# Two rows of cached attention ahead of the prompt's heads, and an explicit list of value homes

## The edit

Rows 0 and 1 are scored ahead of head 0, rows 2 to 5 beside heads 1 to 4, row 6 beside head 6, and row 7 behind the last head. The prompt's values are formed earlier and in other banks of PSUM, the scores of head 0 later. Where `out_begin(0)` lay between the last row's turn and its sum, it now lies ahead of the turn, and `out_begin(1)` ahead of the sum. The values have 10 homes and a written list of which load goes where. The first three key loads follow all panels of the query projection, where they lay between them. The other engines' orders follow suit.

```diff
-V_SLOTS = 12
-HEAD_SLOTS = 6
+V_SLOTS = 10
+HEAD_SLOTS = 4
+ROW_AT = {1: 2, 2: 3, 3: 4, 4: 5, 6: 6}
...
-        VAL_HOME = []
-        for u in range(GROUPS * PAGES):
-            home = u % 10
-            if home < 2 and u >= 2 * 10:
-                home += 10
-            VAL_HOME.append(home)
+        VAL_HOME = [0, 1, 3, 4, 2, 5, 0, 1, 3, 4, 6, 0, 1, 2, 5, 7,
+                    3, 4, 6, 8, 9, 2, 5, 7, 3, 4, 6, 8, 2, 5, 7, 9]
...
-            if u == 2:
+            if uses_before(u) == 0 and home == 2:
                 eng.wait_ge(q_done, HEADS)
-            if u == 3:
+            if uses_before(u) == 0 and home in (3, 4):
                 eng.wait_ge(w_lo_done, ODD_OUT + 2)
-            if u == 5:
+            if uses_before(u) == 0 and home == 5:
...
-            load_matrix(ODD_UQ, d["w_uq"], 0, 6)
-            load_keys(sp, 0)
-            load_matrix(ODD_UQ, d["w_uq"], 6, 7)
-            load_keys(sp, 1)
-            load_matrix(ODD_UQ, d["w_uq"], 7)
-            load_keys(sp, 2)
+            load_matrix(ODD_UQ, d["w_uq"])
+            for u in range(3):
+                load_keys(sp, u)
...
-                pe.wait_ge(kf_done, HEADS + 1)
-                if j >= 2:
-                    pe.wait_ge(vm_done, j - 1)
+                if j == 0:
+                    pe.wait_ge(acc_read, ODD_OUT)
+                if j == 3:
+                    pe.wait_ge(vm_done, 1)
                 for c in range(KT):
-                    last = pe.matmul(ps[:, 4 + j % 2, :], ckv[:, c, j * P:(j + 1) * P], w_uv[:, c, :],
+                    last = pe.matmul(ps[:, j % 3, :], ckv[:, c, j * P:(j + 1) * P], w_uv[:, c, :],
...
                 for h in range(HEADS):
+                    r = ROW_AT.get(h)
                     mla_turn(h, 0)
                     if h + 1 < HEADS:
                         mla_score(h + 1, 0, 1)
                     mla_turn(h, 1)
-                    if h == 0:
-                        turn_new_probs()
                     if h + 1 < HEADS:
                         mla_score(h + 1, 1)
                     mla_turn(h, 2)
-                    if h == 0:
-                        new_values()
-                    if h:
-                        turn_row(h - 1)
-                    score_row(h)
-                    if h:
-                        value_row(h - 1)
+                    if r is not None:
+                        turn_row(r - 1)
+                        score_row(r)
+                        value_row(r - 1)
                     mla_values(h)
-                    if h == ROWS + 1:
+                    if r == ROWS + 1:
                         turn_latents(0)
+                turn_row(ALL_ROWS - 2)
+                score_row(ALL_ROWS - 1)
+                value_row(ALL_ROWS - 2)
+                out_begin(0)
                 turn_row(ALL_ROWS - 1)
-                out_begin(0)
+                out_begin(1)
                 value_row(ALL_ROWS - 1)
-                out_begin(1)
                 turn_latents(1)
...
-                mla_score(0)
+                mla_values_of(0)
                 absorb_turn()
-                for j in range(BLOCKS):
-                    mla_values_of(j)
+                mla_values_of(1)
+                mla_values_of(2)
                 turn_new()
                 score_new()
+                score_row(0)
+                mla_values_of(3)
+                turn_new_probs()
+                mla_score(0)
+                new_values()
+                turn_row(0)
+                score_row(1)
+                value_row(0)
                 attend()
...
@@ scalar engine, ahead of the heads @@
+                for j in range(3):
+                    values_of(j)
+                act.wait_ge(new_turned, 1)
+                act.activation(ckv_new[:], ps[0:NS, 6, 0:KV_LORA], ACT.Copy).then_inc(new_copied, 1)
+                act.wait_ge(new_max, 1)
+                for g in range(GROUPS):
+                    act.activation(p_n[:, g, :], s_new[:, g, :], ACT.Exp, bias=s_nmx[:, g, 0:1], scale=MLA_SCALE,
+                                   accum_out=s_sum[:, g, 0:1]).then_inc(new_exp, 1)
+                row_exp(0)
+                values_of(3)
+                act.wait_ge(new_turned, 2)
+                act.wait_ge(w_lo_done, ODD_OUT + 2)
+                act.activation(p_st2[:].rearrange("p g r -> p (g r)"), ps[0:NS, 7, 0:GROUPS * P], ACT.Copy).then_inc(new_copied, 1)
+                exps(0)
+                row_copy(0)
+                row_exp(1)
...
@@ vector engine @@
                 new_maxima()
+                row_maximum(0)
+                mla_maxima(0)
+                new_add()
                 mla_normalise(0)
+                row_maximum(1)
+                row_add(0)
                 for h in range(HEADS):
+                    row = ROW_AT.get(h)
                     if h + 1 < HEADS:
                         mla_maxima(h + 1)
-                    if h == 0:
-                        new_add()
-                    if h + 1 < HEADS:
                         mla_normalise(h + 1)
-                    row_maximum(h)
+                    if row is not None:
+                        row_maximum(row)
                     mla_lower(h)
-                    if h:
-                        row_add(h - 1)
-                    if h == ROWS + 1:
+                    if row is not None:
+                        row_add(row - 1)
+                    if row == ROWS + 1:
                         sample_latents(0)
+                row_maximum(ALL_ROWS - 1)
+                row_add(ALL_ROWS - 2)
```

More of the change, by code:

```diff
@@ L823, in mla_score @@
                     pe.wait_ge(q_done, HEADS)
+                    pe.wait_ge(vm_done, BLOCKS)
                 for k in range(first, end):
@@ L913, in score_row @@
                 else:
-                    pe.wait_ge(vm_done, BLOCKS)
+                    pe.wait_ge(kf_done, HEADS + 1)
                 for j in range(3):
@@ L1213, in values_of @@
                     act.wait_ge(vm_ready, j + 1)
-                    act.activation(v_mla[:, j, :], ps[:, 4 + j % 2, :], ACT.Copy).then_inc(vm_done, 1)
+                    act.activation(v_mla[:, j, :], ps[:, j % 3, :], ACT.Copy).then_inc(vm_done, 1)
                 def exps(h):
@@ L1221, in exps @@
                                        bias=nmx[:, i:i + 1], scale=MLA_SCALE, accum_out=sm[:, i:i + 1]).then_inc(mla_exp, 1)
[L1222 to L1230, removed]
                 def row_copy(r):
@@ L1245, in row_exp @@
                         act.wait_ge(s_turned, r)
+                    else:
+                        act.wait_ge(w_lo_done, ODD_OUT + 2)
                     act.activation(s_al[:, g, c:c + 1], s_m[:, g, c - 1:c], ACT.Exp, bias=s_nmx[:, g, c:c + 1], scale=MLA_SCALE)
@@ L1257, in odd @@
                            .then_inc(mla_copied, 1)
[L1258 to L1261, removed]
                     if h + 1 < HEADS:
                         exps(h + 1)
-                    if h:
-                        row_copy(h - 1)
+                    if row is not None:
+                        row_copy(row - 1)
                     r = VD * (h % 2)
                     mix_upper(mix_hi[r:r + VD, CT + h // 2, 0:SEQ], ps[r:r + VD, 4, :], mla_out, h + 1)
-                    row_exp(h)
+                    if row is not None:
+                        row_exp(row)
+                row_copy(ALL_ROWS - 2)
+                row_exp(ALL_ROWS - 1)
                 row_copy(ALL_ROWS - 1)
@@ L1709, in odd @@
                     dve.tensor_copy(qt[:, g, :], ps[:, 6 + g, 0:KV_LORA]).then_inc(absorb_copied, 1)
-                mla_maxima(0)
                 dve.wait_ge(qa_ready, 1)
```

## The program it belongs to

```python
def mla_sample_attend(q_abs, q_pe, ckv, k_pe, pool_ckv, pool_kpe, page_table):
    past_ckv = pool_ckv[page_table].reshape(bd, past, c)      # 8 x 2048 x 256
    past_kpe = pool_kpe[page_table].reshape(bd, past, ROPE_DIM)
    kc = jnp.concatenate([past_ckv, ckv], axis=1)
    kp = jnp.concatenate([past_kpe, k_pe], axis=1)
    sc = mla_scores(q_abs, q_pe, kc, kp)
    sc = jnp.where(kpos[None, :] <= qpos[:, None], sc, NEG)
    p = jax.nn.softmax(sc, axis=-1)
    return jnp.einsum('bhqj,bjc->bqhc', p.astype(kc.dtype), kc)

def mla_prompt_attend(q_abs, q_pe, ckv, k_pe):   # blocks of 128 queries, causal, 8 heads
    ...
```

## Where the time went without the edit

| | |
|---|---|
| median of three runs | 2235.59 us |
| the profiled execution's own time | 2234.23 us |
| its span | 2232.6 us |
| TensorE busy | 2152.0 us (96%) |
| VectorE busy | 1033.2 us (46%) |
| ScalarE busy | 707.5 us (32%) |
| keys, loads x size | 128 x 144.0 KB, SyncE queue |
| values, loads x size | 128 x 128.0 KB, GpSimd queue |

### One profiled run, no edit

The page is one execution under the profiler, slowest core; times in us unless marked ns, Lnnn a source line. Parts: engine busy times, 40 slices in busy tenths (PEclk is TensorE's granted clock), DMA queues, the critical chain, the costliest instruction groups (busy, mean ns, idle before and its releaser), DMA issues.

```text
span 2232.6 us, 41359 instructions
## 1 busy us (share of the span) xinstructions
PE 2152.0 (96%) x16632; PEld 2057.4 (92%) x16632; DVE 1033.2 (46%) x1301; ACT 707.5 (32%) x910; POOL 275.4 (12%) x285
## 2 busy tenths in 40 slices
PE   7999999999899999999999999999987799999997
PEld 7999999997799999999999999999843599999997
DVE  5442444555564424445443344556743364433444
ACT  5431222323444412223541222222243234412221
POOL 1001001300140000013000000403135330000003
PEclk9999999996899999999999999999999999999999
DMA  3235223231032322222222223322459522222221
GB/s 129 85 102 130 85 85 100 89 104 33 20 107 91 101 76 81 94 96 74 85 94 89 82 85 106 100 97 81 124 167 276 162 85 90 99 85 78 92 97 66
DMA packets 68853, 218.62 MB, mean 98 GB/s; under 512 B 10669, under 2 KB 23021, under 8 KB 68688
## 3 DMA queue, kind: packets, MB, share of 16 engines
q1 hardware_dynamic: 59440, 192.70, 26.2%
q0 software_dynamic: 9328, 24.75, 4.3%
HBM read 212.65 MB, written 5.78 MB: 98 GB/s over the span
## 4 chain that ended last, share of the span: by engine, by line
PE 88%; DVE 4%; DMA 3%; SPq 2%; ACT 2%; issue 1%; DVEq 0%; ACTq 0%
PE ps L598 83%; DMA keys<-pool_kt 1%; SPq L486 1%; DMA raw<-down 1%; DVE rinv L1315 1%; SPq L469 1%; PE ps L921 1%; DVE w_lo L1305 1%; ACT prob L1123 1%; PE ps L687 0%; PE ps L686 0%; PE ps L713 0%; ACT w_hi L1056 0%; PE ps L609 0%; PE ps L815 0%
## 5 line engine op out<-in xcount | busy, mean ns | idle before, releaser
L598 PE MATMUL ps<-hx_hi,w_hi 128*128 128x272 f32 x3376 | 702.4, 289 | 16.9 <-DVE hx_lo L1326 13.6
L1056 ACT ACTIVATE w_hi<-raw 128x1024 fp32r<-128x1024 f32 (+2 forms) x299 | 335.9, 1123 | 1186.0 <-PE ps L598 1147.1
L598 PE MATMUL ps<-hx_hi,w_lo 128*128 128x272 f32 x3376 | 699.5, 289 | 0.0
L598 PE MATMUL ps<-hx_lo,w_hi 128*128 128x272 f32 x3376 | 696.8, 288 | 0.0
L598 PEld LDWEIGHTS ps<-hx_hi,w_hi 128*128 128x128 f32 x3376 | 531.5, 188 | 20.8 <-issue 14.5
L598 PEld LDWEIGHTS ps<-hx_lo,w_hi 128*128 128x128 f32 x3376 | 531.2, 189 | 0.0
L598 PEld LDWEIGHTS ps<-hx_hi,w_lo 128*128 128x128 f32 x3376 | 527.7, 189 | 0.0
L1305 DVE TENSOR_TENSOR w_lo<-raw,w_hi 128x1024 fp32r<-128x1024 f32 (+2 forms) x299 | 423.2, 1415 | 125.8 <-ACT w_hi L1056 125.7
L598 PE MATMUL ps<-hid_hi,w_hi 128*128 128x272 f32 x1408 | 291.5, 288 | 4.3 <-DVE w_lo L1305 4.3
L598 PE MATMUL ps<-hid_lo,w_hi 128*128 128x272 f32 x1408 | 291.4, 288 | 0.0
L598 PE MATMUL ps<-hid_hi,w_lo 128*128 128x272 f32 x1408 | 291.4, 288 | 0.0
(11 more groups left out here) (282 smaller groups left out, 1566.5 us busy)
## 6 DMA issues: line engine op xcount, KB each, us to landing
raw<-gu SPq DMA_DIRECT2D x176, 512.0 KB, 3.2
raw<-down SPq DMA_DIRECT2D x64, 704.0 KB, 4.0
keys<-pool_kt SPq DMA_DIRECT2D x128, 144.0 KB, 4.0
vals<-pool_v POOLq DMA_DIRECT2D x128, 128.0 KB, 4.3
raw<-odd_in SPq DMA_DIRECT2D x21, 512.0 KB, 3.2
raw<-even_in SPq DMA_DIRECT2D x14, 512.0 KB, 3.2
raw<-even_out SPq DMA_DIRECT2D x8, 512.0 KB, 3.2
raw<-odd_out SPq DMA_DIRECT2D x8, 512.0 KB, 4.0
```

The lines of the kernel that those rows point to most:

```text
L598: last = pe.matmul(acc[slot][0:m, a, 0:TH], w, r[:, t, a * TH:(a + 1) * TH], start=(begin and t == tiles[0] and one == 0), stop=((end if s ...
L1056: act.activation(w_hi[slot][:, 0:cols], raw[slot][:, 0:cols], ACT.Copy).then_inc(w_hi_done, 1)
```

## Expected

The prediction took the cache's transfers to bound the kernel where the change acts. It summed 8 (stream) + 4 - 5 (tail) = 7 us, plus perhaps 1 us for the clock, to 2227 us, range 2213 to 2239 us.

## On the chip

Faster: a run takes 0.51% less time than it did.

The changed kernel takes 2223.81 us (median of 8 runs, 2217.23 to 2229.26) against 2235.06 us before (8 runs on the same chip): 11.25 us less, a ratio of 0.9949 with a 95% interval of 0.9934 to 0.9964. Its profiled execution has a span of 2221.4 us, 11.2 us less than before.

The account below looks back on a forecast made before the run.

Parts of the forecast that it names:

- The bound and the cause: Cache transfers bind the kernel where the change acts; scoring row 0 some 10 us earlier starts later keys that much sooner.
- The size of the stream's term: From 1640 to 1680 us: the earlier key loads save 8 us of 13.6 us of transfer room.
- The room and the values: 1640 to 1680 us: full key buffers leave 13.6 us room; value loads queueing until row 0's sum take part of it.
- The tail: After the last row's scores: 4 us saved, but the second output block, 4.72 us, moves ahead and covers nothing.
- The steadier clock: TensorE's clock, 0.83 from 1680 us on before the change, gets steadier, worth perhaps 1 us more.
- The strongest way to the other side: TensorE idles for row 1's keys before head 0, 10 value homes delay loads, tail adds 5 us: 2246 us.

## Review

### Why the prediction was right, and where its sum was off

The prediction said 2227 us, faster by about 8 us, because the key loads would start some 10 us earlier; measured were 2223.81 us against 2235.06 us, 11.25 us less. The main cause of the outcome is the one it named: key loads start earlier, as rows 0 and 1 are scored earlier and free their buffers. Value loads that also come earlier are a part of it that the prediction had counted as a loss.

- **The bound and the cause.** It said that the transfers of the cache set the pace and were idle early. Before, the sync engine stood 12.8 us until row 0 was scored, and the core moved 138 and 232 GB/s in the two stretches from 1640 to 1680 us; after, that wait is gone and it moved 221 and 278 GB/s. The proof is the changed kernel with the key loads of row 2 and later held back to the old moment (about 1654 us) and no other edit: 2236.4 us against 2233.25 us for the kernel before, so all of the saving goes. (The values fell behind with the keys there, as their homes come free only when rows have been summed.) The other way round, the kernel before, with its old value homes and nothing but row 0's scores moved forward, took 2227.91 us against 2233.25 us, ratio 0.9978 (0.9968 to 0.9988).
- **The size of the stream's term.** It counted 8 us of 13.6 us of room, which it took from the low rates in these two stretches. The traces have row 0's scores begin 12.4 us earlier (1631.43 in place of 1643.83 us) and the last row's end 9.46 us earlier. What it did not spell out is that there are two releases: row 0's scoring frees four buffers, and row 1's, now done at 1645.9 us in place of 1658.4 us, four more. With the second one held back to about its old moment (1657 us) the changed kernel took 2232.22 us against 2234.92 us, only 2.7 us less than before.
- **The room and the values: this step was in part wrong.** It laid the low rates to full key buffers and expected the new value homes to cost part of the room. Key buffers were full only until row 0 had been scored, at 1646.6 us (1643.90 us is where its scores begin); from then on the sync engine issued load after load, one in 3.4 us, without a wait up to 1680 us. From 1660 to 1680 us the changed kernel issued no more keys than before (20 pages and 21), but 21 pages of values in place of 12. The pause for row 0's sum that the prediction foresaw is there, 19.3 us, but three pauses of 12.4, 7.8 and 11.2 us, for homes that the prompt's heads had yet to leave, are gone in return. By 1680 us the changed kernel was 12 pages of keys and 9 of values ahead. How much the values saved by themselves is not shown: their homes were never changed alone.
- **The tail: this step was wrong.** It charged the whole second output block (4.72 us) for covering nothing, against 4 us saved as head 7's values and the wait for the last row's exponentials no longer follow the last row's scores, and so a loss of about 1 us. A block that moves is still work done once; what is lost is only the chain it covered, which showed up as one wait of 1.6 us. In their new place the blocks cover the wait for the last row's exponentials instead, which is 0.7 us with their old order put back. From the last row's scores to the third panel of the output projection the trace before has 25.08 us, the changed kernel's 22.57 us; the other four kernels with the new tail (the changed one with keys held back in either way, or with its first key loads put back, and the kernel before with the new tail alone) have 23.85 to 24.22 us, as 12 matmuls behind that chain ran at half clock in them (3.05 to 3.10 us in place of 1.78 us). With only the output blocks put back in their old order it is 22.16 us. So by these single traces the saved part is 2.9 us and not 4, the moved blocks cost 0.4 us, or 1.7 to 2.1 us where the clock fell, and not 4.7, and the tail as a whole is 0.9 to 2.5 us shorter. The times agree but do not fix it closer: with the output blocks in their old order the changed kernel took 2219.79 us (ratio 0.9942, 0.9922 to 0.9963), and the kernel before with the new tail alone had 0.999 (0.9979 to 1.0002).
- **The steadier clock.** It put 1 us on it. In this pair of traces the granted clock from 1680 to 1700 us hardly moved (0.83 to 0.84), but from 1640 to 1760 us it went from 0.92 to 0.96. The stretches at half clock mostly follow the waits for keys, so this is part of the 9.46 us above and no saving beside it. Over whole executions no difference shows: the median granted clock is 0.979 in the eight runs of the changed kernel and in 19 of the kernel before.
- **The strongest way to the other side.** TensorE idle for row 1's keys ahead of head 0 cost 1.0 us in the trace, as the prompt's scores and the new tokens' values lie in between; with fewer homes the last row still came 9.46 us earlier.
- **The first loads' order** was not in the prediction and brought nothing that could be told: with the three key loads back among the panels of the query projection the changed kernel took 2221.53 us against 2233.25 us (ratio 0.9944, 0.9925 to 0.9963). The changed kernel's projection ended 2.75 us earlier, and a wait of 5.5 us for the last head's queries, in place of 1.5 us, took that back.

The misses in the stream and in the tail went the same way, so the saving came out some 3 us larger than forecast. The placing of rows 2 to 7 and the list of value homes were not tried by themselves. What limits the changed kernel is no longer keys alone: the last two rows are scored without a wait for them, and from 1740 to 1760 us the core moves only 119 GB/s. With the output blocks in their old order the last row's sum waited for a load of values that landed at 1754.10 us.

### What to carry to other kernels

Where loads wait for a buffer, look at what frees the first one, and move that step, not the load: one step of TensorE moved ahead by itself gave 5 us, and holding the second release back took 8 of 11 us away. Then look at every queue that shares the transfers: the values' pauses counted here too. When a block of work is moved away from a chain that it covered, charge the length of the chain, not of the block. Hold a stream back in the new kernel to see whether it, or the new order, makes the gain: one added wait settled this.

### What was not expected of the hardware

The pace of issuing, not only the transfers, limits the key stream when buffers are free. The chain of the kernel before, the sync engine's first two of four issues for each of two loads in turn:

```profile
1648.48 0.32 SPq L486
1649.01 0.32 SPq L486
...
1651.90 0.32 SPq L486
1652.41 0.32 SPq L486
```

A load of four pages comes every 3.4 us, about 2 us of it four issues half a microsecond apart and the rest reading page numbers: 4 x 144 KB in 3.4 us is 173 GB/s. With the values from GpSimd's queue beside it the core reaches 280 GB/s. The Trainium skill, DMA: Bandwidth & Descriptors, section "Issuing engines are not separate DMA queues", says that issuing from several engines saves only the time it takes to initiate the transfers, "which is usually small relative to the DMA itself". For one transfer the trace agrees: an issue takes about 0.5 us, and the page lands 4.1 us after it in the median. For a queue of them it is not small here: at 280 GB/s the four pages move in 2.1 us (an estimate), their four issues take about 2 us and the page numbers 1.4 us more, and the measurement decides.

A short wait can cost more in the clock than in itself. Behind the last row the same 12 matmuls of the output projection took 1.79 us before. With both output blocks ahead of the row's sum, TensorE waits 1.6, 0.6 and 0.7 us with little work between, and then the 12 matmuls took 1.78 us in the changed kernel (granted clock 1.00) but 3.05 to 3.10 us in the other four kernels with that tail: the two with later keys held back, the one with the first key loads put back, and the kernel before with the new tail alone (granted clock 0.50 over them in the last two). What decides between the two is not shown. Row scores behind a wait of over 3 us for keys took 4.03 and 4.48 us in the changed kernel (granted clock 0.52 and 0.50), in place of 2.33 us (granted clock 1.00). The Trainium skill, TensorE: Matmul & The Clock Gate, section "Part 1: The HAM clock gate (the "warmup" mystery)", names two levels, 1.2 and 2.4 GHz; granted clocks of 0.50 and 1.00, and a ratio of about 1.7 to 1.9 for groups of the same matmuls, agree with that.
